# Splitting later chunks from raw x, and reordering small work in a hybrid SSM, attention and ConvGLU layer

## The diff under test

- Only the first chunk of x is scaled by the gain, into another buffer and piece by piece; TensorE's first window waits for single pieces. The later chunks stay raw: ScalarE's high part takes the gain as its scale, in eight pieces a chunk, VectorE's low part is one multiply and subtract in eight pieces, and the dt product uses weights scaled by the gain.
- The squares are halved three times, so that one matmul sums them.
- Loads come in another order; the angles are computed before the second chunk's halving; `take(2)` stands ahead of the weight splits.
- In block 1 the copy of v and the SiLU of C stand ahead of the exponentials, and `decays_end` behind the copy of B.
- The mask on the keys is added by two wide fp32r matmuls in place of eight fp32 ones.
- `down` runs four tiles behind in place of three, with the splits of its weights moved to match, and the first value tile is turned one gate later.

```diff
-DOWN_LAG = 3
+DOWN_LAG = 4
 TAIL = NF - 1 - GROUP
+AHEAD = dict(zip(range(TAIL, NF), (NF - 8, NF - 6, NF - 5, NF - 4, NF - 2)))
...
-            sp.dma_start(vec[:, :], vec_d).then_inc(vec_in, 16)
+            sp.dma_start(vec[:, 0:NK], vec_d[:, 0:NK]).then_inc(gain_in, 16)
             for h in range(2):
-                sp.dma_start(x_sb[:, chunk(0), 4 * h:4 * h + 4], x_d[chunk(0), :, 4 * h:4 * h + 4]).then_inc(x_in[h], 16)
-            unit(0)
-            unit(1)
-            sp.dma_start(cst[:, :], cst_d).then_inc(cst_in, 16)
+                sp.dma_start(x_first[:, k_half[h]], x_d[chunk(0), :, k_half[h]]).then_inc(x_in[h], 16)
+                unit(h)
+            sp.dma_start(vec[:, NK:], vec_d[:, NK:]).then_inc(vec_in, 16)
             unit(2)
+            sp.dma_start(posi[:, :], pos_d).then_inc(pos_in, 16)
             unit(3)
             x_chunk(1)
-            sp.dma_start(wdt[:, :, :], wdt_d).then_inc(wdt_in, 16)
             unit(4)
             unit(5)
             x_chunk(2)
+            sp.dma_start(wdt[:, :, :], wdt_d).then_inc(wdt_in, 16)
+            sp.dma_start(cst[:, :], cst_d).then_inc(cst_in, 16)
             unit(6)
             unit(7)
             x_chunk(3)
-            sp.dma_start(posi[:, :], pos_d).then_inc(pos_in, 16)
...
             def h_high(i):
...
                 for h in range(2):
-                    act.wait_ge(x_scaled, 2 * i + h + 1)
-                    nc.scalar.activation(h_chunk(i, 0, k_half[h]), x_sb[:, chunk(i), k_half[h]], ACT.Copy).then_inc(h_hi, 1)
+                    if i:
+                        for k in range(4 * h, 4 * h + 4):
+                            ins = nc.scalar.activation(h_chunk(i, 0, k), x_sb[:, chunk(i), k], ACT.Copy, scale=one("g_mix", k))
...
                 if b == 1:
+                    act.wait_ge(v_turned, 1)
+                    nc.scalar.activation(vt[:, :, :], flat(pu[:, :, :])[:, 0:3 * KV_H * HD].rearrange("p (r c) -> p r c", r=3), ACT.Copy).then_inc(v_done, 1)
+                    act.wait_ge(c_conv, 1)
+                    nc.scalar.activation(CT[:, :, :], cconv[:, :, :], ACT.Silu).then_inc(c_silu, 1)
                     nc.scalar.activation(ea[:, :], vec[:, VEC["a_log"]], ACT.Exp)
...
-            def scale_x(i):
-
-                if not i:
-                    dve.wait_ge(vec_in, 16)
-                for h in range(2):
-                    dve.wait_ge(x_squared, 2 * i + h + 1)
-                    for k in range(4 * h, 4 * h + 4):
-                        ins = nc.vector.tensor_scalar(x_sb[:, chunk(i), k], x_sb[:, chunk(i), k], one("g_mix", k), None, ALU.mult)
-                    ins.then_inc(x_scaled, 1)
+            def scale_x():
+
+                dve.wait_ge(gain_in, 16)
+                for k in range(NK):
+                    if k % 4 == 0:
+                        dve.wait_ge(x_in[k // 4], 16)
+                    nc.vector.tensor_scalar(x_sb[:, chunk(0), k], x_first[:, k], one("g_mix", k), None, ALU.mult).then_inc(x_scaled, 1)
 
             def halve_x(i):
 
                 sq = x_sq[i % 2]
+                dve.wait_ge(x_squared, 2 * i + 2)
                 c.link(nc.vector.tensor_tensor(sq[:, 0:4], sq[:, 0:4], sq[:, 4:], ALU.add))
-                nc.vector.tensor_tensor(sq[:, 0:2], sq[:, 0:2], sq[:, 2:4], ALU.add).then_inc(x_halved, 1)
+                c.link(nc.vector.tensor_tensor(sq[:, 0:2], sq[:, 0:2], sq[:, 2:4], ALU.add))
+                nc.vector.tensor_tensor(sq[:, 0], sq[:, 0], sq[:, 1], ALU.add).then_inc(x_halved, 1)
...
+                        for k in range(4 * h, 4 * h + 4):
+                            ins = nc.vector.scalar_tensor_tensor(h_chunk(i, 1, k), x_sb[:, chunk(i), k], one("g_mix", k), h_chunk(i, 0, k).bitcast(F32), ALU.mult, ALU.subtract)
...
-            scale_x(0)
+            scale_x()
             halve_x(0)
-            scale_x(1)
+            dve.wait_ge(vec_in, 16)
+            wave_angles()
             halve_x(1)
             h_low(1, 0)
             invert_rms(0)
             take(0)
-            scale_x(2)
+            dve.wait_ge(wdt_in, 16)
+            nc.vector.tensor_tensor(wdt_gained[:, :, :], wdt[:, :, :], each(vec[:, VEC["g_mix"]], 32), ALU.mult).then_inc(wdt_scaled, 1)
             halve_x(2)
+            take(1)
             h_low(2, 1)
-            take(1)
             invert_rms(1)
-            scale_x(3)
             halve_x(3)
             h_low(3, 2)
             h_low(0, 3)
+            take(2)
             split_lo(0)
-            split_lo(1)
             x_dead(dve)
-            take(2)
             take(3)
             take(4)
             invert_rms(2)
-            wave_angles()
+            split_lo(1)
             take(5)
...
                 if b == 1:
                     c_convolve()
-                    decays_end()
...
                 if b in (1, 2):
                     read_b(b - 1)
+                if b == 1:
+                    decays_end()
...
-                if 2 <= f < TAIL:
-                    split_lo(SPLIT_NO["down", f - 2])
-                if f == TAIL:
-                    split_lo(SPLIT_NO["down", f - 1])
+                if 3 <= f < TAIL:
+                    split_lo(SPLIT_NO["down", f - 3])
+                if f in (TAIL, NF - 2):
+                    split_lo(SPLIT_NO["down", AHEAD[f] + 1])
...
-                            ins = mm(marks[:, n, :], qT[rows, qs:qs + P], kT[rows, m, ks:ks + P], start=True, stop=a == 2)
-                            if a == 1:
-
-                                ins = mm(marks[:, n, 0:CHUNK], ones[rows, :], vec[rows, VEC["key_mask"]], start=False, stop=True)
+                            ins = mm(marks[:, n, :], qT[rows, qs:qs + P], kT[rows, m, ks:ks + P], start=a == 2 or n % 4 == 0, stop=a == 2)
+                    if a == 1:
+                        ins = mm(marks[:, 4 * s:4 * s + 4, 0:CHUNK], ones_r[:, :], over(key_mask[:, :], 4), start=False, stop=True)
...
-                if f % GROUP == 0:
+                if f == 1:
+                    turn_value(0)
+                if f and f % GROUP == 0:
                     turn_value(f // GROUP)
```

More of the change, by code:

```diff
@@ L191, in build @@
     wdt = sb("wdt", [P, NK, 32])
+    warm = sb("warm", [P, 1])
     raw = [sb(f"raw{n}", [P, D]) for n in range(EARLY_SLOTS)]
@@ L202, in build @@
     CT = sb("CT", [P, SSM_G, NE])
+    wdt_gained = CT[:, :, :].rearrange("p g t -> p (g t)")[:, 0:NK * 32].rearrange("p (k c) -> p k c", k=NK)
     zy = sb("zy", [P, 2, NK, NE])
@@ L224, in build @@
                  + [(f"prob{n}", [P, 8, P], F32) for n in range(2)] + [("probT", [P, 8, P], F32), ("aT", [P, 8, NE], F32)])
-    x_sb, aT, probT, ang, turns, wave, ksq, k_wide, craw, cconv, rest, qraw, turned, qsq = (
-        late[n] for n in ("x_sb", "aT", "probT", "ang", "turns", "wave", "ksq", "k_wide", "craw", "cconv", "rest", "qraw", "turned", "qsq"))
+    x_sb, aT, probT, turns, ksq, k_wide, cconv, rest, qraw, turned, qsq = (
+        late[n] for n in ("x_sb", "aT", "probT", "turns", "ksq", "k_wide", "cconv", "rest", "qraw", "turned", "qsq"))
     xall, W, Ce, prob = ([late[f"{n}{i}"] for i in range(2)] for n in ("xall", "W", "Ce", "prob"))
@@ L245, in build @@
     posi, dtT = S[:, 0:NKEY].bitcast(I32), conv[1]
+    wave, ang = (S[:, NKEY:3 * NKEY].rearrange("p (w t) -> p w t", w=2), S[:, 3 * NKEY:])
+    spins = cb[:, :, :, :].rearrange("p g t n -> p (g t n)")[:, 0:2 * NKEY].rearrange("p (w t) -> p w t", w=2)
+    craw = before_b[:, 4 * NKEY:4 * NKEY + 2 * NC_].rearrange("p (m t) -> p m t", m=2)
     x_sq = [sq.rearrange("p (k t) -> p k t", k=NK) for sq in (flat3(zy)[:, 0:NK * NCH], three["conv"][:, :, :].rearrange("p a b -> p (a b)"))]
     k_wave, q_wave = turns, rest[:, :, 0:NQ]
-    first = share(nc, ctx, [("hT", [P, NK, 2, L], F32R)],
+    first = share(nc, ctx, [("hT", [P, NK, 2, L], F32R)], [("ahead_of_x", [P, (NK - 1) * 2 * L], F32), ("x_first", [P, NK, NCH], F32)],
                   [(f"raw{s}", [P, D], F32) for s in range(EARLY_SLOTS, SLOTS)] + [("w_hi2", [P, D], F32R), ("w_lo2", [P, D], F32R)]
@@ L255, in build @@
     xnT, zr = zr[:, :, :].rearrange("p k t -> p (k t)")[:, 0:D], zr[:, :, :]
+    x_first = first["x_first"]
     w_hi, w_lo = w_hi + [first["w_hi2"]], w_lo + [first["w_lo2"]]
@@ L300, in build @@
     x_in = [sem(f"x_in{n}") for n in range(NCHUNK + 1)]
+    gain_in, wdt_scaled = sem("gain_in"), sem("wdt_scaled")
     raw_in = [sem(f"raw_in{n}") for n in range(SLOTS)]
@@ L403, in square_x @@
                     act.wait_ge(x_in[i + 1 if i else h], 16)
-                    nc.scalar.activation(x_sq[i % 2][:, k_half[h]], x_sb[:, chunk(i), k_half[h]], ACT.Square).then_inc(x_squared, 1)
+                    src = x_sb[:, chunk(i), k_half[h]] if i else x_first[:, k_half[h]]
+                    nc.scalar.activation(x_sq[i % 2][:, k_half[h]], src, ACT.Square).then_inc(x_squared, 1)
             def h_high(i):
+                if i == 1:
+                    act.wait_ge(gain_in, 16)
+                    act.wait_ge(x_scaled, NK)
+                    act.wait_ge(x_squared, 2)
```

(70 more changed lines are left out.)

13 lines of the change are left out of this document (3 added, 10 removed).

## The computation

```python
h = rmsnorm(x, norm_mix)                        # x: 1024 tokens x 1024
z, xbc, dt_raw, q, k, v = split(h @ w_in)       # 1024 | 1536 | 16 | 1024 | 256 | 256
xs, bs, cs = split(silu(causal_dwconv(xbc)))    # 4 taps
dt = softplus(dt_raw + dt_bias); a = -exp(a_log)
y = ssd_chunked(xs, dt, a, bs, cs) + d_skip * xs
ssm_out = rmsnorm(y * silu(z), ssm_norm)
q, k = partial_rope(rmsnorm(q)), partial_rope(rmsnorm(k))
attn_out = band_attention_with_sinks(q, k, v, sinks)   # 16 heads, 4 kv heads, window 128
x = x + concat(ssm_out, attn_out) @ w_out
h2 = rmsnorm(x, norm_ffn)
gate, val = split(h2 @ w_ffn_in)                # 2 x 2816
gate = causal_dwconv(gate)                      # 3 taps
x = x + (silu(gate) * val) @ w_ffn_out
```

## Where the time went without the edit

| what | value |
|---|---|
| time, median of 3 runs | 390.26 us (390.16 to 403.35) |
| profiled execution, its own time | 391.74 us |
| its span on the slowest core | 390.1 us (cores 388.0 to 390.1) |
| TensorE busy | 362.0 us (93%) |
| VectorE, ScalarE, GpSimd busy | 257.7, 187.0, 48.6 us |
| mean granted clock of the cores | 0.991 to 0.998 |
| chain that ended last | PE 56%, DVE 15%, issue 11%, ACT 10%, DMA 4% |

### Profiler output for the unedited kernel

How to read it: one execution, slowest core, us unless ns; L and a number is a source line. 1 busy time by engine, 2 the same in 40 slices (tenths; PEclk the granted TensorE clock), 3 DMA queues, 4 the chain that set the end, 5 groups by cost and what they waited for, 6 DMA issues and landing times.

```text
span 390.1 us, 7087 instructions; the slowest of 8 cores (388.0 to 390.1 us)
## 1 busy us (share of the span) xinstructions
PE 362.0 (93%) x2316; PEld 312.3 (80%) x2316; DVE 257.7 (66%) x456; ACT 187.0 (48%) x306; POOL 48.6 (12%) x57
## 2 busy tenths in 40 slices
PE   0699989979999999999999999999999999999983
PEld 0588978858878787887787789999887888889972
DVE  0459996778674676646656774225578778878674
ACT  1146621326234255334726433516666666667551
POOL 1000002900021620302110301021200000000000
PEclk9999999989998999999999999999999999999999
DMA  6999964010110101100110099999999999999001
GB/s 152 314 328 333 336 193 163 0 55 2 54 55 0 55 1 55 44 13 0 55 55 0 3 263 322 332 335 339 339 313 305 302 320 323 342 335 303 11 0 55
DMA packets 18179, 66.36 MB, mean 170 GB/s; under 512 B 2016, under 2 KB 2400, under 8 KB 17760
## 3 DMA queue, kind: packets, MB, share of 16 engines
q1 hardware_dynamic: 18144, 65.91, 52.3%
HBM read 65.38 MB, written 0.52 MB: 169 GB/s over the span
## 4 chain that ended last, share of the span: by engine, by line
PE 56%; DVE 15%; issue 11%; ACT 10%; DMA 4%; SPq 1%; ACTq 1%; DVEq 1%; POOLq 0%
PE ps_proj L1308 19%; PE ps_proj L1129 15%; PE ps_proj L1415 6%; PE ps_attn L1441 6%; DVE conv L876 5%; DMA x_sb<-x 4%; ACT w_hi L397 3%; PE ps_turn L1333 2%; PE ps_turn L1319 2%; ACT prob L435 2%; DVE x_sb L713 1%; ACT conv L452 1%; DVE w_lo L704 1%; DVE hT L725 1%; PE ps_proj L1230 1%
## 5 line engine op out<-in xcount | busy, mean ns | idle before, releaser
L1308 PE MATMUL ps_proj<-hT,w_hi 128*128 128x512 f32 x320 | 81.6, 408 | 0.0
L704 DVE TENSOR_TENSOR w_lo<-raw,w_hi 128x1024 fp32r<-128x1024 f32 x54 | 65.9, 1222 | 10.0 <-ACT w_hi L397 7.1
L1308 PEld LDWEIGHTS ps_proj<-hT,w_hi 128*128 128x128 f32 x320 | 60.1, 193 | 14.5 <-issue 1.1
L397 ACT ACTIVATE w_hi<-raw 128x1024 fp32r<-128x1024 f32 x54 | 56.4, 1045 | 4.3 <-DMA raw<-w 4.1
L1129 PE MATMUL ps_proj<-x_sb,raw 128*128 128x136 f32 (+2 forms) x224 | 35.0, 317 | 14.5 <-DVE x_sb L713 13.0
L876 DVE SCALAR_TENSOR_TENSOR conv<-pre,vec_sb,conv 128x1024 f32<-128x1024 f32 x30 | 44.1, 1471 | 6.1 <-ACT conv L452 4.0
L1129 PEld LDWEIGHTS ps_proj<-x_sb,raw 128*128 128x128 f32 x224 | 32.0, 195 | 17.9 <-issue 15.8
L1129 PEld LDWEIGHTS ps_proj<-h,raw 128*128 128x128 f32 x352 | 42.7, 190 | 1.9 <-issue 0.2
L1129 PE MATMUL ps_proj<-h,raw 128*128 128x130 f32 x352 | 43.1, 275 | 0.0
L1308 PE MATMUL ps_proj<-hT,w_lo 128*128 128x512 f32 x160 | 40.7, 396 | 0.0
L1308 PEld LDWEIGHTS ps_proj<-hT,w_lo 128*128 128x128 f32 x160 | 30.1, 188 | 7.3
(11 more groups left out here) (225 smaller groups left out, 559.6 us busy)
## 6 DMA issues: line engine op xcount, KB each, us to landing
raw<-w SPq DMA_DIRECT2D x114, 512.0 KB, 8.3
x_sb<-x SPq DMA_DIRECT2D x3, 1024.0 KB, 20.1
x_sb<-x SPq DMA_DIRECT2D x2, 512.0 KB, 7.3
x_own<-x_ext SPq DMA_DIRECT2D x1, 520.0 KB, 6.0
out<-o SPq DMA_DIRECT2D x2, 256.0 KB, 2.1
cst_sb<-cst SPq DMA_DIRECT2D x1, 459.0 KB, 11.9
vec_sb<-vec SPq DMA_DIRECT2D x1, 149.0 KB, 2.6
wdt<-w_dt SPq DMA_DIRECT2D x1, 128.0 KB, 15.9
```

The costliest lines, as they stand in the source:

```text
L397: nc.scalar.activation(w_hi[buf(n)][:, :], raw[slot(SPLIT[n])][:, :], ACT.Copy).then_inc(w_hi_done, 1)
L704: nc.vector.tensor_tensor(w_lo[buf(n)][:, :], raw[slot(SPLIT[n])][:, :], w_hi[buf(n)][:, :].bitcast(F32), ALU.subtract).then_inc(w_lo_done, 1)
L1308: ins = mm(pa[:, n, :], weights[wt][:, k * P:(k + 1) * P], hT[:, k, part_, n * 512:(n + 1) * 512], start=k == 0 and wt == "hi" and part_ = ...
```

## Timing with the edit

Change in run time: -1.0%.

The changed kernel is faster by about 1%: the ratio of its times to those of the kernel before is 0.9897, with a 95% interval of 0.9864 to 0.9931. Its undisturbed executions took 385.56, 385.58, 387.29 and 388.52 us, on average 386.7 us; those of before, 390.16 to 391.36, on average 390.7 us. That is 3.9 us in place of the 9.5 us forecast. Undisturbed are executions in which all cores hold a mean granted clock of 0.99 or more; in many others of either kernel some cores have a mean granted clock of 0.95 or lower (in the changed kernel's profiled execution of 402.4 us these are cores 6 and 7), so all that follows compares executions, cores or stretches at the full clock, and says where that was not to be had.

A forecast was written before the change was run, and what follows sets the result against it. Only head, block 1 and tail could move the end, TensorE being nearly full elsewhere; head 4.0, block 1 1.8, FFN 1.0, tail 2.2 and mask 0.5 sum to 9.5 us: 390.3 becomes 380.8 us, range 376 to 386.

The forecast's parts named there:

- the new order of the feed-forward network: Feed-forward stretch: first value tile turned one gate later, 1.0 us, and a fourth down kept back, 2.2 us.
- The first value tile: Feed-forward network: TensorE's 1.0 us wait for the first value tile goes when its turn comes one gate later.
- The tail: End of the feed-forward network: a fourth down kept back fills TensorE, regaining 2.2 of 3.2 us of waits.
- The head: Before block 0: fewer scalings leave 2 us, the take ahead of the weight splits adds 2 us; 4.0 us earlier.
- a shorter chain on VectorE: Head: three scalings of 2.19 us dropped, less halvings, subtraction pieces and ScalarE's copies, leaving 2 us.
- the take ahead of the weight splits: Head: the take no longer stands behind two weight subtractions (2.36 us), so block 0 starts 2 us earlier.
- Block 1 and the mask: Block 1: v first removes a 2.3 us wait, later decays cost 0.5 us: 1.8 us; two wide mask matmuls: 0.5 us.
- the angles: Head: the angles move into idle time; no gain was counted for them.
- The feared stall of the blocks behind block 1: Blocks 2 to 4: logarithm waits for B's copy, each could stall TensorE 3 us or more; 393 us without head gain.

## Review

### Why the prediction was wrong

I forecast 380.8 us, that is 9.5 us less; the undisturbed executions gave 386.7 us on average, 3.9 us less and just above the range of 376 to 386 us. The main cause: the new order of the feed-forward network, which was to bring 3.2 us, costs 3 us. With that order alone put back in the changed kernel, the median span of the cores at the full clock fell from 384.25 to 381.2 us, where the kernel before had 388.55 us on the same chip. So everything ahead of the feed-forward network was worth 7.35 us there, and 3.05 us of it were given back: about half in the feed-forward stretch itself (108.0 us in place of 106.5), the rest in the final wait for the store (at a median 3.4 us in place of 1.7).

- **The first value tile, forecast −1.0 us, measured +1.6 us: the step that failed.** I saw TensorE wait 1.0 us for the copy of a value tile and took it to be the first tile, which the change turns one gate later. The wait is that of the last group, at 373 us; it is still there in the changed kernel, with 0.96 us at 365 us, and the first turn never waited. Turning the first tile behind gate 1 instead made VectorE idle 2.26 us for it, ScalarE 2.35 us for VectorE, and each engine's list behind that, the weight splits above all, came later; TensorE then waited 0.49 and 0.17 us in the value products and 0.70 us at the first down product. In the kernel before, with that one move alone, the stretch from the first value matmul to the eviction of the output grew from 106.3 to 107.9 us on every core, and the time by 1.9 us (ratio 1.0049, interval 1.0033 to 1.0065).
- **The tail, forecast −2.2 us, measured −0.3 us: a second step that failed.** I read the waits for the hidden tile and the low weights as holes that TensorE could fill with one more product kept back. Four tiles of lag alone in the kernel before moved the stretch from 106.35 to 106.05 us and gave no gain in time (ratio 1.0012, interval 0.9994 to 1.0031): the wait for the hidden tile became one for the low weights. The tail is as long as VectorE needs to make its inputs: with most of the last four low-part subtractions left out, the stretch from the last gate to the eviction fell from 11.55 to 9.0 us and both waits for low weights in it were gone. Late turn and lag add up to +1.3 us of the +1.5 us that their common order costs in this stretch; what the rest is was not tested.
- **The end of the program, not in the sum, up to +1.9 us.** The final wait for the store is 1.7 to 2.1 us on the cores of the kernel before and 1.7 to 3.8 us in the changed one. With the old feed-forward order it is 1.7 to 1.9 us again. The longer waits go with a 16 KB code fetch that falls into the store. Within one program the cores that have it and those that have not differ in the same way: with the lag of four alone, one core fetched 1.5 to 2 us after the eviction began and waited 2.7 us, the seven others, whose fetch came 5 us after it or is not seen there, 1.8 to 2.0 us. I did not move that fetch by itself, so this part is read from traces alone.
- **The head, forecast −4.0 us, measured −4.7 us, with the shares wrong.** At the full clock block 0 starts at a median of 51.5 us in place of 56.2. I gave half to a shorter chain on VectorE and half to the take ahead of the weight splits. With that take put behind both splits again, the median core lost 4.4 us, and block 0 started at 56.2 us or later: nearly all of the gain hangs on the take. Part of the loss was the clock: after 3.50 us of waiting TensorE's windows ran at 0.72. That the sum came near is luck, since one share was far too large and the other too small. The scalings saved were mostly eaten by the pieces: the high parts of a chunk take 3.29 us in eight pieces where they took 2.1 in two, the low parts 3.25 where they took 2.35, and the last chunk's arrival sets the squares.
- **Block 1 and the mask, forecast −2.3 us, measured −4.0 us at the median** (from block 0 to the first z matmul 167.6 us before, 163.6 in the changed kernel). The size of block 1's order was right, its parts were not, which is luck: putting it back cost the forecast 1.8 us, but by a wait of 1.1 us for v and one of 1.1 us for the SiLU of C, which I had not counted, less 0.3 us for the decays, which I had put at 0.5. The other 1.2 us of the wait for v point to the angles, which I had put at nothing because they move into idle time. With them out of VectorE's list behind the head, GpSimd's rotation of q ended sooner and VectorE's pass no longer ran beside it: one step took 0.29 us in place of 1.00, the convolution 5.58 in place of 6.02. That is read from traces; no run moved the angles alone. The two wide mask matmuls saved 0.6 us (TensorE's scores under the mask took 2.70 us in place of 3.32). The feared stall of the blocks behind block 1 did not come.
- **Why the time moved less than most cores did.** The median core at the full clock went from about 388.6 to 382.5 us, but the slowest core sets the time, and the cores now lie further apart: 381.1 to 385.8 us in the undisturbed execution of 387.3 us, 388.0 to 390.1 us in the profiled one of before. Two things in the traces spread them, the store's wait of 1.7 to 3.8 us and the start of block 0, which ran from 50.8 to 53.9 us on cores at the full clock in a second trace of the changed kernel (55.8 to 57.6 before). What sets that last spread was not tested.

### What to carry to other kernels

A line of waits names an operation and not which of its runs waited: before a wait is put into a sum, find the time at which it stands, or a move may be made to cure a wait that lies elsewhere and delay what waited for nothing. On engines that work through their lists in order, the price of a later input is all that stands behind it, the weight splits here (1.6 us for one turn moved by one gate). And keeping more products back fills a busy engine's holes only if the engines that feed it are not themselves the limit; where they are, take work from them, or put the small operation that releases the busy engine ahead of their bulk work, as the take here. Work that moves into idle time is not worth nothing by that: ask what stood behind it in its old place, as GpSimd's rotation behind the angles here.

### What the runs showed of the hardware

- A code fetch goes with a longer last store. In a second trace of the changed kernel seven cores show one packet of 0.02 MB on the instruction queue 1.5 to 3 us after the eviction of the output began; their two output transfers of 256 KB each took 2.9 to 3.3 us to land and SyncE waited 2.9 to 3.8 us, where the eighth core, without that packet, had 2.1 and 1.7 us. In the first trace two cores had the packet at the start of the eviction or just ahead of it, and two 5 us after it; their transfers took 2.1 to 2.2 us. The Trainium skill, "Runtime: NRT & Kernel Launch", section "Instruction fetch mechanics", says that code is streamed in blocks of 16 KiB by the sequencer's own DMA queue and that crossing a block is mostly hidden. The size agrees with these traces (19 packets of 0.31 MB in the kernel before); that it was not hidden where it met the last store is read from these traces, and no run moved the fetch alone.
- A wait can be followed by a lower granted clock. After TensorE had waited 3.50 us in the head, 32 matmuls ran at a granted clock of 0.72, the mean of a stretch between its two levels of 1.2 and 2.4 GHz, and took 5.45 us; with a wait of 0.23 us they ran at 1.00 and took 3.94 us. After the wait of 2.3 us for the copy of v in block 1 of the kernel before, six cores had 0.68 to 0.70 for 5.4 us and core 0, with 2.3 us of waiting too, 1.00.
- VectorE's work beside GpSimd's took longer here. A step of 128x128 took 1.00 us while GpSimd multiplied beside it, on seven cores of the kernel before, and 0.29 us on the eighth, where GpSimd had ended; in the changed kernel with block 1's order put back, where GpSimd was through earlier, it took 0.29 us on all eight.
- At a lower clock a delay of the other engines can vanish from TensorE's waits. On a chip where TensorE was granted 0.87 from 220 to 370 us, in the changed kernel with block 1's order put back, the late turn kept, TensorE's waits of 0.49, 0.17 and 0.70 us behind the late turn were not there on core 0: its own slower work hides what the other engines are late with.
